# GpSimd's ropes of the second differential pair, moved in front of the end of the last projection group

### What is the reference?

```python
proj = jnp.einsum('btd,dp->btp', x, w_in[l])
(a_q, a_k, a_v, b_q, b_k, b_v, c_q, c_k, c_v, d_q, d_k, d_v, i_q, i_k, i_w) = jnp.split(proj, offsets, axis=-1)
o_a = chunked_relpos_attention(a_q, a_k, a_v, rel_bias[l])
o_b = sliding_window_gqa_sinks(rope(b_q, cos64, sin64), rope(b_k, cos64, sin64), b_v, sinks[l])
o_c = differential_attention(rope(c_q, cos32, sin32), rope(c_k, cos32, sin32), c_v, lam, diff_subln_g[l], lambda_init)
o_d = dsa_attention(rope(d_q, cos64, sin64), rope(d_k, cos64, sin64), d_v, rope(i_q, cos32, sin32), rope(i_k, cos32, sin32), i_w)
x = layer_norm(DEEPNORM_ALPHA * x + jnp.einsum('btm,md->btd', mix, w_out[l]), ln_g[l, 0], ln_b[l, 0])
hid = jnp.square(jax.nn.relu(jnp.einsum('btd,df->btf', x, w_up[l])))
x = layer_norm(DEEPNORM_ALPHA * x + jnp.einsum('btf,fd->btd', hid, w_down[l]), ln_g[l, 1], ln_b[l, 1])
```

### What was edited?

The ropes of the second C pair get their scratch from two raw weight buffers, `wraw[0]` and `wraw[1]`, in place of `turn1` and `turn2`. Their wait for the last group is split up: in front of these ropes only the evictions of the first five groups are waited for (`p_out` at 40). The wait for the last group's products (`p_ready` at 48) now stands in front of the B ropes, which still use `turn1` and `turn2`, and that for its evictions (`p_out` at 48) in front of the D ropes, which read them. The wait for the first pair's turns (`qk_lo`) is dropped.

```diff
-            def turn(v, heads, cs, half, t0, nt):
+            def turn(v, heads, cs, half, t0, nt, spare_=None):
...
-                u, w = (z[:, 0:nt * heads * half].rearrange("p (t h d) -> p t h d", t=nt, h=heads) for z in (turn1, turn2))
+                u, w = (z[:, 0:nt * heads * half].rearrange("p (t h d) -> p t h d", t=nt, h=heads) for z in spare_ or (turn1, turn2))
...
                 pool.wait_ge(S["w_lo"], STACK_SLAB)
                 pool.wait_ge(const_loaded, 80)
-                pool.wait_ge(S["qk_lo"], 4)
-                pool.wait_ge(S["p_ready"], 8 * len(GROUPS))
-                pool.wait_ge(S["p_out"], 8 * len(GROUPS))
+                pool.wait_ge(S["p_out"], 8 * (len(GROUPS) - 1))
                 for c0 in (C_Q, C_K):
-                    turn(block(c0 + P, P), 4, cs32, DQK_C // 2, 0, TILES)
+                    turn(block(c0 + P, P), 4, cs32, DQK_C // 2, 0, TILES, (wraw[0], wraw[1]))
                 nc.gpsimd.memset(zero_p[:], 0.0).then_inc(S["pool_roped"], 1)
                 pool.wait_ge(S["pool_roped"], 1)
+                pool.wait_ge(S["p_ready"], 8 * len(GROUPS))
...
                 pool.wait_ge(S["ones_set"], 1)
+                pool.wait_ge(S["p_out"], 8 * len(GROUPS))
                 for t0 in range(0, TILES, 2):
                     turn(raw_d[:, t0:t0 + 2, 0:5 * HD], 5, cs64, HD // 2, t0, 2)
```

### What did one profiled run look like?

One profiled execution on the slowest core, in us unless ns is written; L12 is line 12 of the kernel. 1 busy time (PEld: TensorE's weight loads), 2 busy tenths in 40 slices (PEclk: granted clock), 3 DMA queues, 4 the chain that ended last, 5 costly groups with the idle time before them and its releaser, 6 DMA issues.

```text
span 2707.5 us, 36986 instructions
## 1 busy us (share of the span) xinstructions
PE 2614.4 (97%) x12480; PEld 2044.8 (76%) x12480; DVE 1829.4 (68%) x3426; ACT 1227.4 (45%) x2463; POOL 1245.7 (46%) x1010
## 2 busy tenths in 40 slices
PE   8999899999999999999999998999999999999997
PEld 7788557768887878787787885676788788787876
DVE  3788786745868283754959887766359672838458
ACT  2466454442343544535425664444424436345453
POOL 5432800014665675746364327000155756657551
PEclk9999999999999999999999999999999999999999
DMA  5312334623442405142252123345224324141412
GB/s 158 87 48 50 70 86 88 131 80 131 138 170 109 140 16 202 63 145 85 68 136 58 48 64 70 74 97 132 112 90 166 129 109 140 65 168 47 173 57 82
DMA packets 117011, 276.68 MB, mean 102 GB/s; under 512 B 16186, under 2 KB 25338, under 8 KB 110394
## 3 DMA queue, kind: packets, MB, share of 16 engines
q1 hardware_dynamic: 107384, 248.99, 31.2%
q10 hardware_dynamic: 9440, 25.33, 2.6%
HBM read 194.67 MB, written 25.39 MB: 81 GB/s over the span
## 4 chain that ended last, share of the span: by engine, by line
PE 38%; DVE 6%; POOL 3%; issue 2%; ACT 1%; SPq 0%; DMA 0%; ACTq 0%; DVEq 0%; POOLq 0%
PE ps L1458 3%; PE ps L1618 3%; PE ps L1616 3%; PE ps L1617 3%; PE ps L1241 2%; PE ps L1243 2%; PE ps L1242 2%; PE ps L1647 2%; POOL wlo L1202 2%; PE ps L1649 2%; PE ps L1648 2%; PE ps L1511 1%; PE ps L1509 1%; PE ps L1510 1%; PE ps L1577 1%
## 5 line engine op out<-in xcount | busy, mean ns | idle before, releaser
L1202 POOL TENSOR_TENSOR wlo<-block,whi 128x512 fp32r<-128x512 f32 x252 | 347.9, 1382 | 260.2 <-ACT whi L1713 256.2
L1202 POOL TENSOR_TENSOR wlo<-wraw,whi 128x512 fp32r<-128x512 f32 (+2 forms) x240 | 317.1, 1322 | 233.2 <-ACT whi L1713 217.0
L1200 POOL CAST whi<-wraw 128x512 fp32r<-128x512 f32 (+2 forms) x152 | 106.3, 699 | 605.8 <-DMA wraw<-in_w_out 288.5
L1713 ACT ACTIVATE whi<-block 128x512 fp32r<-128x512 f32 x252 | 158.3, 631 | 373.1 <-PE ps L1618 169.9
L1647 PE MATMUL ps<-whi,x_place 128*128 128x512 f32 x784 | 311.0, 397 | 12.5 <-POOL wlo L1202 7.6
L2465 DVE TENSOR_TENSOR x_place<-hidden,x_place 128x512 fp32r<-128x512 f32 x196 | 236.0, 1246 | 125.1 <-ACT x_place L1938 123.2
L1649 PE MATMUL ps<-whi,x_place 128*128 128x512 f32 x784 | 310.6, 396 | 0.0
L1855 ACT ACTIVATE probT<-ps 128x512 f32<-128x512 f32 (+2 forms) x456 | 204.9, 456 | 229.9 <-PE ps L1442 73.9
L1648 PE MATMUL ps<-wlo,x_place 128*128 128x512 f32 x784 | 308.9, 394 | 0.0
L1458 PE MATMUL ps<-probT,raw 128*65 128x512 f32 (+2 forms) x720 | 262.9, 448 | 0.0
L1241 PE MATMUL ps<-whi,xhi 128*128 128x512 f32 (+1 forms) x640 | 243.8, 381 | 0.8 <-POOL wlo L1202 0.7
(11 more groups left out here) (275 smaller groups left out, 6609.8 us busy)
## 6 DMA issues: line engine op xcount, KB each, us to landing
x_place<-x_sums SPq DMA_DIRECT2D x48, 1024.0 KB, 5.4
block<-in_w_up SPq DMA_DIRECT2D x120, 256.0 KB, 3.7
wraw<-in_w_in SPq DMA_DIRECT2D x80, 256.0 KB, 2.7
slot<-q_part SPq DMA_DIRECT2D x72, 256.0 KB
slot<-k_part SPq DMA_DIRECT2D x72, 256.0 KB
wraw<-in_w_out SPq DMA_DIRECT2D x64, 256.0 KB, 2.7
down_raw<-in_w_down SPq DMA_DIRECT2D x64, 256.0 KB, 7.7
wraw<-in_w_up SPq DMA_DIRECT2D x48, 256.0 KB, 2.8
```

The costliest lines, as they stand in the source:

```text
L1202: nc.gpsimd.tensor_tensor(lo, loaded, hi.bitcast(F32), ALU.subtract).then_inc(S["w_lo"], 1)
```

### How fast was the old version?

| what | value |
|---|---|
| median of three runs | 2706.5 us |
| the profiled execution, its time | 2709.23 us |
| the profiled execution, its span | 2707.5 us |
| PE busy | 2614.4 us, 97% |
| DVE busy | 1829.4 us, 68% |
| ACT busy | 1227.4 us, 45% |
| POOL busy | 1245.7 us, 46% |
| mean granted TensorE clock | 0.993 of full speed |

### Did it help?

The kernel now needs 0.51% less time.

The changed kernel takes 2694.01 us (median of four runs, 2691.59 to 2695.27); the kernel before took 2706.86 us beside it (four runs, 2705.37 to 2710.4). The ratio is 0.9949, with a 95% interval of 0.9937 to 0.9961: 12.85 us faster. The forecast was 2695.3 with a range of 2690 to 2702. The profiled execution of the changed kernel took 2694.55 us with a span of 2692.8, against 2707.5 of the span before, so the traces differ by 14.7 us.

What follows compares the result with a forecast made beforehand. TensorE, busy nearly all the time, was taken as the bound, so its standstills could be won: 6.9 us in layer 0 plus 4.3 in layer 1, 11.2 off the median 2706.5, gave 2695.3 us, range 2690 to 2702.

Steps and rivals of the forecast that it cites:

- The start of the ropes: C ropes: GpSimd's own last subtraction sets their start, 259.9 and 1601.9 us; they end 10.8 and 14.2 us before TensorE asks.
- The two waits: TensorE's waits for GpSimd's memset behind the C ropes go: 5.0 us in layer 0, 1.3 in layer 1, 6.3 together.
- what is late next is the clock and VectorE: At TensorE's first turn, once the waits go: only clock and VectorE are late next; the turn's bank was free before.
- the sign of being wrong that the prediction names last: A new wait in place of `zero_p`, showing that something else was due at 287 us as well; no size given.
- The clock behind the waits: Work behind the removed waits runs at a higher granted clock: 1.5 us in layer 0, 0.8 in layer 1.
- VectorE beside GpSimd: End of second job: VectorE operations shorten as B ropes end earlier; 1.7 us in layer 1, 0.4 in layer 0.
- The second low clock in layer 1: Behind TensorE's fourth turn, clock 0.59 for 3.62 us of work: between 0 and 1.5 us gained, 0.5 taken.
- Row maxima beside the moved ropes: First job's row maximum has 0.9 us of slack: between 0 and 0.5 us lost per layer, 0 taken.
- The rival in which the maxima's pieces are held: Last projection group: VectorE's 24 maxima pieces wait for running ropes and delay TensorE's scores; 2721.5 us, chance 0.04.
- The D ropes: They come earlier, so VectorE's later work meets them elsewhere: between -1.4 and +1.4 us per layer, 0 taken.
- The sum: Layer 0 gains 6.9 us and layer 1 4.3, together 11.2 us.

### Why was the prediction right?

**The start of the ropes: right.** Own subtraction as the last to come, 16.45 us for the ropes, and no TensorE wait in the last projection group.

**The two waits: right, with its next sentence wrong.** Both are gone; the first turn in layer 0 comes 4.80 us sooner of the 5.0. But the step "what is late next is the clock and VectorE" failed. A DMA was due too: ScalarE's eviction of the first turn waits for the stacking of the first pair, and gives 2.11 + 1.18 = 3.3 us back. It could have been read before: the changed kernel's eviction tile is the first pair's, and the row that names the transfer was hidden only because GpSimd was later. The runs with the later load and without the C ropes show it from both sides. It is the sign of being wrong that the prediction names last, a new wait in place of `zero_p`.

**The clock behind the waits: right in layer 0, too small in layer 1.** From first to second turn it was 4.15 us before; now it is 4.76 with 2.11 of wait in it, so the work itself takes 2.65 and 1.50 came back, as forecast. In layer 1 it was 4.12 and is 3.82 with 1.18 of wait, 2.64 of work: 1.48 instead of 0.8. Another 1.07 came back in front of the first turn: from the landing of the row of maxima to the turn 3.39 us with 1.32 of wait before, 1.00 now. The forecast had left this stretch at half clock since "the pause for the DMA stays"; the pause did (1.49 us, 0.74 shorter), but the clock was 1.00 behind it. The second execution of the changed kernel shows the same (a pause of 1.77 us, then 1.01 to the turn).

**VectorE beside GpSimd: met in layer 1 by luck, too small in layer 0.** From third to fourth turn it takes 1.89 us less in layer 1 (7.81 to 5.92; forecast 1.7; the wait for `mr` gave 0.17 of it) and 1.31 less in layer 0 (7.74 to 6.43; forecast 0.4). In layer 0 the forecast had the scalings still beside the B ropes at 297.7; the DMA wait, unforeseen, pushed them to 301.53. In layer 1 it had VectorE's row start 1.0 us behind the end of the B ropes. It started 0.44 us in front of that end even with the DMA wait, because the clock and the shorter pause in front of the first turn gave more than forecast; the last rope held the join, and the scalings followed. With the DMA wait removed the row falls back into the ropes in both layers, and 0.81 us of the wait for `other` are back, as the run with the later load shows. The rule of the Trainium skill that the prediction cites ("GPSIMD Engine Reference", Key points) agrees with the joins of row maxima, which have two SBUF inputs and grew (0.16 to 0.90 us). The scalings grew too (0.35 to 1.37); whether they run in a two-port mode no row here shows.

**The second low clock in layer 1: too small.** From the fourth turn to the same score of 256 columns it was 4.32 us and is 2.67: 1.65 instead of 0.5. The next wait for `mr` is 0.59 shorter besides.

**Row maxima beside the moved ropes: right at 0.** The first join took 0.71 us and its row was ready at 268.04; TensorE turned it at 268.36 without a wait. The slack of 0.9 us is 0.3 now. The rival in which the maxima's pieces are held fell: a piece of 512 still takes 0.69 us.

**The D ropes: taken as 0, with 1.4 us in layer 0 and 1.6 in layer 1 won where they used to lie.** They now end in front of VectorE's row behind the fourth job. Their closing memset in layer 0, first in the kernel before and then in the changed one, stood 65.7 and now stands 52.3 us behind the first score:

```profile
340.86 0.10 POOL L1170 MEMSET zero_p<- 128x1 f32 x1
```

```profile
328.53 0.10 POOL L1170 MEMSET zero_p<- 128x1 f32 x1
```

The waits for `mr` behind the fourth job, 0.65 and 0.38 us before, are gone. At the turn of the sixth row of maxima layer 0 is 6.83 us ahead of the kernel before, 1.38 more than at the fourth turn; layer 1 is 9.05 ahead, 1.57 more than its terms above give. Whether all of it is the D ropes' was not tested.

**The sum.** Layer 0, up to the first score of layer 1, is 7.5 us shorter where 6.9 was forecast: 5.45 at the fourth turn (4.80 + 1.50 + 1.31 - 2.11, less 0.05), then 1.38 from behind it, less 0.70 for a later pair's wait for `q_part` (0.9 before, 1.6 now), and 1.35 behind the attention, not taken apart. Layer 1 with its end is 8.2 us shorter where 4.3 was forecast: 3.12 at the first turn (1.32, 1.07 and 0.74), 1.48 and 1.89 up to the fourth, less 1.18 and 0.07, then 2.24 (1.65 and 0.59) and 1.57, less 0.19 for the later pair and 0.62 behind the attention. With the first 100 us, 1.0 the other way, that is the 14.7 us of the spans. The medians differ by 12.85 us, since the profiled execution of before lay 2.4 us above its median and the one of after 0.5. So the forecast of 11.2 was near because its errors offset each other: it left out a loss of 3.3 us, and it took layer 1's clock, and with it what follows, for 4 us, the stretch of the D ropes for 3 us and layer 0's VectorE for 0.9 us too little. That is in part luck. The range, too, has a wrong sum in it: the upper bounds of the gains that the prediction names add up to 13.6 us, not 15, and only with the D ropes' full 1.4 us in both layers do they reach the lower end of 2690.

### What carries over to other kernels?

When a wait on one engine is removed, list what else the same consumer's chain needs at that moment, DMA landings and tile reuse included, with the time at which each was ready: the next one behind `zero_p` was a transfer that no wait row showed. Two limits only a few microseconds apart trade places, so an edit that does nothing alone (the later bias load, 0.9997) can bring the next step sooner beside another one (by 1.6 us at the fourth turn). And a lost wait is worth more than its own length where the granted clock had fallen behind it: of the change's gain about 5.7 us (1.50, 1.48, 1.07 and 1.65) went with the clock, against 6.1 of the wait itself. Of these, 1.07 lie behind a pause that stayed.

### What was not expected of the hardware?

Pauses of TensorE of similar length left different clocks: behind 1.49 us for the row of maxima and 2.11 us for `q_part` the granted clock was 1.00 in the changed kernel, and behind 1.77 us for the row of maxima in its second execution; behind 2.23 us for the row of maxima it was 0.53 in the kernel before, and behind 1.86 us 0.61 with the B ropes held. What decides it was not tested. And one more load of 512 KB on another engine's queue delayed the stacking, by about 2 us in the first pair of traces, without any row of the profile naming it; only taking it away did.
